# Attention outputs copied from their bank by ScalarE and gated later in memory, with attention ticks and the handing over of the normalized input rearranged

### What is the reference?

```python
def rms_norm(x, g):
    xf = x.astype(jnp.float32)
    y = xf * lax.rsqrt(jnp.mean(xf * xf, axis=-1, keepdims=True) + EPS) * g.astype(jnp.float32)
    return y.astype(x.dtype)
...
def even_layer(x, norm_g, w_in, pool_w, pool_scale, q_gain, k_gain, w_out, rel_bias):
    B, T, _ = x.shape
    h = rms_norm(x, norm_g) @ w_in
    p_in, p_gate, dq, dk, dv, d_gate, iq, ik, iw = split_cols(h, EVEN_SPLITS)
...
    o = dsa_attention(q, k, dv, iq, ik, iw, rel_bias, topk)
    dy = jax.nn.silu(d_gate) * o.reshape(B, T, DSA_WIDTH)
    return x + jnp.concatenate([py, dy], axis=-1) @ w_out

def odd_layer(x, norm_g, w_in, q_gain, k_gain, sinks, w_out, rel_bias):
    B, T, _ = x.shape
    h = rms_norm(x, norm_g) @ w_in
    q, k, v, gate = split_cols(h, ODD_SPLITS)
...
    o = swa_sink_attention(q, k, v, sinks, rel_bias)
    return x + (jax.nn.silu(gate) * o) @ w_out
...
def second_block(x, ...):
    for l in range(DEPTH_2):
        h = rms_norm_2(x, norm_mix_g[l])
        proj = h @ w_in[l]
        q, k, v, xr, gr, sc_b, sc_c, sc_x, g_pre = jnp.split(proj, offs, axis=-1)
        y_a = moba_attention(q.reshape(heads), k.reshape(heads), v.reshape(heads),
                             rel_table) @ w_attn_o[l]
...
        x = x + (g_a * y_a + g_b * y_b + g_c * y_c) @ w_out[l]
        h = rms_norm_2(x, norm_mlp_g[l])
        x = x + jnp.square(jax.nn.relu(h @ w_mlp_up[l])) @ w_mlp_down[l]
    return rms_norm_2(x, final_g)
```

### What does the change do?

The transposed attention output is copied from PT to TF by ScalarE. VectorE then multiplies TF in place with the gate where there is one (layers 1 and 2), and the high and low parts are taken later, by the tick that `gate_at` names. The output is transposed one tick earlier (`flush == 1`, it was 2). Each engine's work in a tick is reordered over the units due in it. The start ticks of units, of the sums of squares and of the Silus are moved; the Silu of layer 1 is cut in two halves. H is handed over by single tiles, with a wait ahead of each tile in the first projection of a layer, is split in groups of two at the end of a layer, and the residual is added one slice of splitting earlier. The new semaphores `gated` and `silu1` carry the new order.

```diff
@@ -72,11 +72,15 @@
 L1_INDEX, L1_QUERIES, L1_ATTEND, L1_POOL = 16, 32, 48, 80
+L1_SILU = (58, 65)
+L2_SILU = (25, 41, 56, 65)
 L2_ORDER = ("q0", "q1", "g0", "q2", "g1", "q3", "g2", "g3")
-L2_SUMS = (10, 24, 40, 53)
-L2_START = (13, 27, 43, 56)
+L2_SUMS = (10, 20, 34, 52)
+L2_VAR = (11, 21, 35, 52)
+L2_ROOT = (11, 21, 35, 53)
+L2_START = (13, 27, 41, 55)
 L3_CONV, L3_GATES, L3_LRU, L3_SC = 28, 48, 59, 48
@@ -163,7 +167,11 @@
     def due(self, tick):
         return [(u, tick - at, (tick - at - 7 - self.units[u][1]) if self.units[u][2] else None)
-                for u, at in enumerate(self.at) if 0 <= tick - at <= 12]
+                for u, at in enumerate(self.at) if 0 <= tick - at <= 13]
+    def gate_at(self, u):
+        return 2 if u == len(self.units) - 1 or self.hd == MHD else 4 if (self.heads, u) == (SWA_HEADS, 9) else 3
 def index_banks(qt):
@@ -172,9 +180,9 @@
     return [[h0 + 2 * m + odd for m in range(n)] for h0 in range(0, DSA_HEADS, 2 * n) for odd in range(2)]
-DSA = Attention(DSA_HEADS, HD, 0, [L1_ATTEND + 2 + n for n in (0, 4, 7, 11, 13, 17, 20, 24)])
+DSA = Attention(DSA_HEADS, HD, 0, [L1_ATTEND + 2 + n for n in (0, 4, 7, 10, 14, 18, 21, 24)])
 SWA = Attention(SWA_HEADS, HD, DSA_HEADS,
-                [start + n for start in L2_START for n in ((0, 4, 8, 11) if start < L2_START[3] else (0, 3, 6, 8))])
+                [start + n for start in L2_START for n in ((0, 4, 7, 10) if start < L2_START[3] else (0, 3, 6, 9))])
 MOBA = Attention(MOBA_HEADS, MHD, DSA_HEADS + SWA_HEADS, [5, 12, 19, 26])
 BEFORE = {}
...
@@ -417,6 +425,8 @@
                     wl = WL[:, slot].rearrange("p (k n) -> p k n", k=4)
                     for k in range(4):
                         kt = 4 * j + k
+                        if tiles is not None:
+                            pe.wait_ge(hl_ready, tiles + kt + 1)
                         for n in range(2):
                             c = slice(n * P, (n + 1) * P)
                             mm = two(ps[:, n], wh[:, k, c], wl[:, k, c], R2[:, k0 + kt],
@@ -507,7 +517,7 @@
                                            v_of(4 * chunk + h, kt), start=(c == 0 and kt == 0),
                                            stop=(kt == qt), skip_group_check=True)
                         mm.then_inc(pv_done, 1)
-                    if flush == 2:
+                    if flush == 1:
                         transposes([o_sb[:, b * P:(b + 1) * P] for b in range(4)],
                                    (o_ready, fl + 1), ot_ready, (ot_taken, fl + 1))
...
@@ -520,7 +530,7 @@
-            gemm(H2, ready=(hl_ready, 0, 1))
+            gemm(H2, tiles=0)
             pe.wait_ge(consts_set, 1)
             ssq(0)
...
@@ -750,39 +760,60 @@
             def token_root():
                 root(TF[:, 0:T], TF[:, T:])
-            def h_hi(gain, t0, ready):
+            def h_hi(gain, t0, n, ready):
                 act.wait_ge(*ready)
-                for k in range(4):
-                    ins = act.activation(HH[:, bass.ds(t0 + k, 1), :], X[:, bass.ds(t0 + k, 1), :], ACT.Copy,
-                                         scale=small[:, bass.ds(t0 + (SMALL[gain] + k), 1)])
-                ins.then_inc(hh_ready, 1)
+                for k in range(n):
+                    act.activation(HH[:, bass.ds(t0 + k, 1), :], X[:, bass.ds(t0 + k, 1), :], ACT.Copy,
+                                   scale=small[:, bass.ds(t0 + (SMALL[gain] + k), 1)]).then_inc(hh_ready, 1)
             def paired_residual_blocks(gain, tick):
-                for b in range(4):
-                    if b < 2:
-                        wide_splits(2 if b else 14, None if b else tick)
-                    else:
+                wide_splits(14, tick)
+                first = (psum_free, blk.value)
+                splits(1)
+                h_hi(gain, 0, 4, first)
+                splits(1)
+                used.add(2)
+                blk.add()
+                second = (psum_free, blk.value)
+                splits(2)
+                h_hi(gain, 4, 4, second)
+                splits(2)
+                used.add(4)
+                blk.add()
+                h_hi(gain, 8, 2, (psum_free, blk.value))
+                for t0 in (10, 12, 14):
+                    wide_splits(4)
+                    h_hi(gain, t0, 2, (psum_free, blk.value))
+            def residual_blocks(gain):
+                with loop(act, 2, rounds) as i:
+                    for b in range(4):
                         wide_splits(4)
-                        wide_splits(4)
-                    h_hi(gain, 4 * b, (psum_free, blk.value))
-            def residual_blocks(gain):
-                with loop(act, 2, rounds) as i:
-                    for b in range(2):
-                        wide_splits(4)
-                        wide_splits(4)
-                        h_hi(gain, 8 * i + 4 * b, (psum_free, blk.value))
+                        h_hi(gain, 8 * i + 2 * b, 2, (psum_free, blk.value))
             def attend(a, tick):
                 u0, _, pk0, f0 = BEFORE[a]
                 L = LBUF[a]
-                for u, d, flush in a.due(tick):
-                    chunk, qt, _ = a.units[u]
-                    pk, fl = pk0 + a.n_packs(u), f0 + a.n_flushes(u)
+                due = [(u, d, flush, a.units[u][0], a.units[u][1], f0 + a.n_flushes(u))
+                       for u, d, flush in a.due(tick)]
+                for u, d, flush, chunk, qt, fl in due:
+                    if d - 5 in range(len(a.packs(u))):
+                        k = pk0 + a.n_packs(u) + d - 5
+                        act.wait_ge(pt_ready, k + 1)
+                        if k >= 2:
+                            act.wait_ge(pv_done, k - 1)
+                        act.activation(pts[:, k % 2, :].rearrange("p (b q) -> p b q", b=4), PT[:, :, :],
+                                       ACT.Copy).then_inc(pt_taken, 1)
+                    if flush == 1:
+                        act.wait_ge(ot_ready, fl + 1)
+                        act.activation(TF[:, :].rearrange("p (b q) -> p b q", b=4), PT[:, :, :],
+                                       ACT.Copy).then_inc(ot_taken, 1)
+                for u, d, flush, chunk, qt, fl in due:
                     if d == 3:
                         nk = P * (qt + 1)
                         act.wait_ge(max_ready, u0 + u + 1)
@@ -794,16 +825,10 @@
                                                  bias=neg_max[:, u % 4, h:h + 1],
                                                  accum_out=sums[:, fl % 2, c + h:c + h + 1])
                         ins.then_inc(p_ready, 1)
-                    if d - 5 in range(len(a.packs(u))):
-                        k = pk + d - 5
-                        act.wait_ge(pt_ready, k + 1)
-                        if k >= 2:
-                            act.wait_ge(pv_done, k - 1)
-                        act.activation(pts[:, k % 2, :].rearrange("p (b q) -> p b q", b=4), PT[:, :, :],
-                                       ACT.Copy).then_inc(pt_taken, 1)
-                    if flush == 3:
+                for u, d, flush, chunk, qt, fl in due:
+                    if flush == a.gate_at(u):
                         t0 = 4 * (a.n_flushes(u) // 2) + (HALF if a is DSA else 0)
-                        act.wait_ge(ot_taken, fl + 1)
+                        act.wait_ge(ot_taken if a is MOBA else gated, fl + 1)
                         act.activation(GH[:, t0:t0 + 4, qt * P:(qt + 1) * P],
                                        TF[:, :].rearrange("p (b q) -> p b q", b=4), ACT.Copy).then_inc(gh_ready, 1)
...
@@ -843,10 +868,12 @@
                     act.activation(SQ1[:, :, :], S[:, HALF:2 * HALF, :], ACT.Square).then_inc(once["q1_squared"], 1)
                 if n == L1_QUERIES + 4:
                     root(TF[:, 0:32], TF[:, T:T + 32])
-                if n == L1_ATTEND + 16:
-                    act.wait_ge(psum_free, 17)
-                    act.activation(S[:, 16:24, :], S[:, 16:24, :], ACT.Silu).then_inc(once["silu1"], 1)
                 attend(DSA, n)
+                if n in L1_SILU:
+                    half = L1_SILU.index(n)
+                    act.wait_ge(psum_free, 15 + 2 * half)
+                    g = S[:, 16 + 4 * half:20 + 4 * half, :]
+                    act.activation(g, g, ACT.Silu).then_inc(silu1, 1)
                 if n == L1_POOL - 5:
                     act.wait_ge(once["pooled"], 1)
                     act.activation(GH[:, 0:8, :], S[:, 0:8, :], ACT.Copy).then_inc(once["pooled_hi"], 1)
@@ -876,19 +903,19 @@
                     act.activation(KSQ2[:, :, :], KV2[:, 0:2, :], ACT.Square).then_inc(once["ksq2"], 1)
                 if n == 5:
                     root(TF[:, :].rearrange("p (a t) -> p a t", a=2), o_sb[:, :].rearrange("p (a t) -> p a t", a=2))
-                if n + 2 in L2_SUMS:
-                    j = L2_SUMS.index(n + 2)
+                if n + 1 in L2_SUMS:
+                    j = L2_SUMS.index(n + 1)
                     act.wait_ge(psum_free, L1_BLOCKS + 4 + 2 * L2_ORDER.index(f"q{j}"))
```

(137 more changed lines are left out.)

### What does the profiler show before the change?

The page is one execution under the profiler, slowest core; times in us unless marked ns, Lnnn a source line. Parts: engine busy times, 40 slices in busy tenths (PEclk is TensorE's granted clock), DMA queues, the critical chain, the costliest instruction groups (busy, mean ns, idle before and its releaser), DMA issues.

```text
span 2440.6 us, 37616 instructions
## 1 busy us (share of the span) xinstructions
PE 2367.8 (97%) x13848; PEld 2064.6 (85%) x13848; DVE 1556.2 (64%) x1877; ACT 1163.3 (48%) x1540; POOL 114.3 (5%) x102
## 2 busy tenths in 40 slices
PE   7999999998989999999999999999999999999997
PEld 6888798887778888888888888888888888888886
DVE  6677667765655755587955666666655555655655
ACT  5444644464563443546555445544543543543542
POOL 0002202000001100000000000002000000000002
PEclk9999999999999999999999999999999999999999
DMA  6445354554434555455565555555655655565563
GB/s 222 157 157 171 130 184 162 173 163 131 138 112 141 200 186 181 156 173 176 178 199 185 193 187 183 192 188 171 197 186 186 186 186 188 182 190 189 179 193 112
DMA packets 116800, 424.81 MB, mean 174 GB/s; under 512 B 13183, under 2 KB 13463, under 8 KB 116680
## 3 DMA queue, kind: packets, MB, share of 16 engines
q1 hardware_dynamic: 113472, 413.19, 51.8%
q0 software_dynamic: 2112, 7.43, 1.0%
q10 hardware_dynamic: 1096, 2.49, 0.3%
HBM read 420.88 MB, written 2.18 MB: 173 GB/s over the span
## 4 chain that ended last, share of the span: by engine, by line
PE 88%; DVE 7%; ACT 4%; issue 1%; DMA 0%; ACTq 0%; DVEq 0%
PE GP L393 49%; PE GP L394 25%; PE GP L392 4%; DVE WL L1037 2%; PE GP L391 2%; ACT WH L725 1%; PE OP L506 1%; PE GP L383 1%; DVE H L1095 1%; PE GP L384 1%; PE GP L385 1%; PE PT L472 1%; PE LOG L490 1%; ACT H L757 1%; PE LOG L541 1%
## 5 line engine op out<-in xcount | busy, mean ns | idle before, releaser
L1037 DVE TENSOR_TENSOR WL<-RAW,WH 128x1024 fp32r<-128x1024 f32 x784 | 960.0, 1237 | 732.3 <-ACT WH L725 728.5
L393 PE MATMUL GP<-H,WH 128*128 128x512 f32 x3810 | 1368.3, 401 | 18.3 <-DVE WL L1037 14.9
L725 ACT ACTIVATE WH<-RAW 128x1024 fp32r<-128x1024 f32 x784 | 822.5, 1058 | 978.2 <-PE GP L394 619.1
L394 PE MATMUL GP<-H,WL 128*128 128x256 f32 x3810 | 1073.6, 282 | 0.0
L393 PEld LDWEIGHTS GP<-H,WH 128*128 128x128 f32 x3810 | 721.6, 189 | 190.5 <-issue 20.3
L394 PEld LDWEIGHTS GP<-H,WL 128*128 128x128 f32 x3810 | 726.4, 191 | 4.3
L393 PE MATMUL GP<-G,WH 128*128 128x512 f32 x1664 | 591.6, 399 | 4.2 <-DVE WL L1037 4.2
L394 PE MATMUL GP<-G,WL 128*128 128x256 f32 x1664 | 468.2, 281 | 0.0
L393 PEld LDWEIGHTS GP<-G,WH 128*128 128x128 f32 x1664 | 313.4, 188 | 79.5 <-issue 4.6
L394 PEld LDWEIGHTS GP<-G,WL 128*128 128x128 f32 x1664 | 315.2, 189 | 2.4
L1059 DVE TENSOR_TENSOR S<-GP,LO 128x512 f32<-128x512 f32 (+1 forms) x145 | 99.3, 685 | 8.9 <-ACT LO L737 8.1
(11 more groups left out here) (238 smaller groups left out, 1570.2 us busy)
## 6 DMA issues: line engine op xcount, KB each, us to landing
RAW<-w_dram SPq DMA_DIRECT2D x784, 512.0 KB, 3.5
B<-bias_rows POOLq DMA_DIRECT2D x14, 512.0 KB, 5.0
X<-x_dram ACTq DMA_DIRECT2D x4, 512.0 KB, 9.7
y_dram<-S SPq DMA_DIRECT2D x4, 512.0 KB, 2.6
ONEHOT<-onehot_dram ACTq DMA_DIRECT2D x1, 148.5 KB
small<-small_dram ACTq DMA_DIRECT2D x1, 130.0 KB, 3.9
ident<-const_dram ACTq DMA_DIRECT2D x1, 64.0 KB
bias_rows<-ROWS_SB POOLq DMA_DIRECT2D x1, 48.0 KB, 1.8
```

The source lines that it names most:

```text
L393: pe.matmul(o, wh, r2, start=start, stop=False, skip_group_check=True)
L394: return pe.matmul(o[:, 1, :], wl, r2[:, 0, :], start=False, stop=False, skip_group_check=True)
L725: act.activation(WH[:, slot], RAW[:, slot], ACT.Copy).then_inc(hi_ready, 1)
L1037: dve.tensor_tensor(WL[:, slot], RAW[:, slot], WH[:, slot].bitcast(F32), ALU.subtract)\
```

### What were the times without the change?

| what | value |
|---|---|
| median of 3 runs | 2444.87 us (2442.38 to 2445.85) |
| profiled execution, its time | 2442.34 us |
| its span in the trace | 2440.6 us |
| TensorE matmuls busy | 2367.8 us (97%) |
| VectorE busy | 1556.2 us (64%) |
| ScalarE busy | 1163.3 us (48%) |
| chain that ended last | PE 88%, DVE 7%, ACT 4%, issue 1% |
| mean DMA rate | 174 GB/s |

### What happened to the run time?

Change in run time: -1.1%.

The kernel took 2414.99 us (median of 4 runs, 2414.45 to 2419.44) against 2443.73 us before (4 runs): a ratio of 0.9886, with a 95% interval from 0.9874 to 0.9898, or 28.7 us less. The profiled execution took 2414.65 us with a span of 2412.8 us.

A forecast was written before the change was run, and what follows sets the result against it. TensorE is busy 97% of the span, so only its waits can give time. Copy 10 us, clock 3, H 2, Silus and ticks 2, less 2 for added copies: 15 us less, 2430 us, between 2416 and 2445 us.

The forecast's parts named there:

- the copy by ScalarE: In attention, freeing PT early removes 19 us of TensorE waits for the gated output; half counted as gained, 10 us.
- the handing over of H: At layer handovers, passing the normalized input by tile acts on 3.5 us of TensorE waits: 1 to 3 us, 2 summed.
- ticks and Silus: In attention, moving them takes apart some of the chain of exponentials, table load, Silu and logits: 2 us gained.
- the clock: Between 600 and 770 us the granted clock is 0.92, worth up to 13.6 us; 3 us counted as regained.
- added copies: Sixteen more copies, 9.3 us, on ScalarE, which is busy half of the time; counted as a 2 us cost.
- the next wait: In attention, TensorE's wait for weights or logits ends close behind the gated copy's, so half of 19 us is gained.
- the strongest way to the other side: At 600 to 770 us, ScalarE's copies delay weight rounding and exponentials; layer 2's last ticks lose 10 us: 2455 us; slower 0.1.

### Why the direction was right and the size wrong

The forecast was 2430 us, a gain of 15 us of which 10 for the copy by ScalarE, 2 for the handing over of H, 2 for ticks and Silus, 3 for the clock and -2 for added copies. The measured time is 2414.99 us, just below the range's lower end of 2416, a gain of 28.7.

The main cause of the outcome is in attention, two things that work only together. One is that the output's bank is emptied in the very tick of its transposes. The other is the new ticks, under which no transposes of probabilities want the bank in that tick. On top of the new handover of H (2435.4 us) the early copy with the old ticks took 2431.6 us, and the new ticks with a copy one tick late took 2437.1 us; both together took 2415.0. So alone they bring 4 and -2 us, neither clear of the noise, and together 20. In the traces TensorE waited 17.3 us for ScalarE's copies of the probabilities with the early copy and the old ticks (3.8 in the kernel before), 15.8 us for the copy of the output with the new ticks and the late copy, and for neither with both. The second cause is the handover of H: 8.9 us when put into the kernel before by itself, 11.7 when taken out of the changed one.

Point by point:

- *The copy removes the waits for the gated output, 19 us, of which half is gained, 10 us, since the next wait ends close behind.* This step failed. The waits did vanish, 14.3 and 4.7 us, but the 4.7 us were a wait for the reading of the sums of squares and not for the gated output. With the old ticks the copy brought 3.8 us. The next wait was not for weights or logits, as forecast: it was for the copies of the probabilities out of the same bank, 17.3 us, and for the scaled output, 9.3 us. The engine, to which the forecast gave merit, has none that could be measured: with the copy on VectorE in the same tick the kernel took 2414.8 us.
- *Moved ticks and Silus bring 2 us.* This step failed. With the old ticks put back the changed kernel lost 16.6 us; with the old spacing alone 5.9, with the old starts alone 6.6. The chain before ran through exponentials, table load and Silu at 597 and 676 us, as the forecast read it; it didn't turn this into time. The two ticks 40 and 41 of layer 2 (sums of squares, a Silu and an output's transposes) took 17.4 us and now take 8.7; with the old ticks put back they took 13. Against this the sums of squares make ticks 34 and 35, where they now stand, 3.3 us longer. Ticks 75 and 76, where TensorE waited 3.7 us for the last low part of the gated output and then ran at the lower clock, took 12.0 and now 6.8, but this isn't of the moved ticks: with the old ones put back they took 6.8 too. For the table load itself the Trainium skill, "ScalarE: Activation LUTs", section "What ACT_TABLE_LOAD costs", gives about 1283 ns, and this trace agrees with 1283 ns.
- *TensorE waits only 3.5 us for H, so tile-wise handover brings 1 to 3 us.* The mechanism was right and the term mis-sized: it measured 8.9 to 11.7. The same delay also comes as a wait for weights, since VectorE makes the low parts of both. The waits for the low parts of the weights were 19.1 us before, of which 13.9 are one wait at the start; with the new handover alone they are 14.1, of which 13.1 at the start. So some 4 us more of waits hung on it. They and the lower clock after them were left out.
- *The clock gives 3 us back.* Within the spans TensorE's clock stood at 1.2 GHz for 55.1 us before and 41.8 after. At half of 2.4 GHz half of such time is lost, so 6.7 us came back, counted within the parts above and not beside them. The Trainium skill, "TensorE: Matmul & The Clock Gate", section "Terms", states the same rule for the penalty. The trace agrees: the same matmuls were busy 7.1 us less. Single executions differ here as well, as the kernel with the copy on VectorE in the same tick, which is equally fast, stood at 1.2 GHz for 34.6 us.
- *The added copies on ScalarE cost 2 us, or 10 in the strongest way to the other side.* No such loss shows. ScalarE's busy time rose by 15.6 us, of which the sixteen copies of 0.59 us are 9.5 and four more table loads 5.1, and with the copies on VectorE the kernel's time was the same.

What isn't settled: layer 1's attention got 4.1 us slower, and 2.7 with the copy on VectorE in the same tick. The new spacing of its units isn't the reason, as with the old one put back it was 4.7 slower; the halved Silu and the earlier transposes were not tried apart. Nor was it run what the gate in memory and the transposes one tick earlier bring without the early copy, or the new ticks with the old way of the output. And it is not split, within the handover, how much the waits by tile bring and how much the earlier subtractions.

### What carries over to other kernels?

When one bank serves several users in a pipelined schedule, ask which tick empties it and who comes next before asking which engine is free: here a copy of 0.68 us, one tick late, cost 22 us. Do the part that needs late data (a gate) in memory, so that the bank doesn't wait for it, and move the schedule in the same step; judged alone, neither showed a gain clear of the noise. And when a burst of small work on one engine delays a stream that another engine lives on, its cost stands in the list of waits under the stream's name: add those rows to the burst's own. Before a wait goes into a sum, look up the line that ended it: here 4.7 us of the 19 that were put down to the gated output belonged to another user of the bank.

### What did the runs show that was not expected?

- One emptying operation a tick late undid 22.1 us, of which TensorE's waits for it are 15.8 us; the time at 1.2 GHz was 49.3 us in its trace and 41.8 us in the changed kernel's.
- The same copy of 128x512 out of the bank took 0.59 us on ScalarE and 0.68 us on VectorE, and the kernel's time didn't tell them apart (2414.99 and 2414.82 us).
- After TensorE's wait of 3.7 us that ended at 754.9 us in the kernel before, the clock stood at 1.2 GHz, and matmuls of 256 columns followed each other every 0.21 us for nearly 6 us, in place of every 0.12 us.
